# Fewer and larger DMAs, and a buffer region shared across phases, in a hybrid encoder layer

**Profiler page.** How to read it: one execution, slowest core, us unless ns; L and a number is a source line. 1 busy time by engine, 2 the same in 40 slices (tenths; PEclk the granted TensorE clock), 3 DMA queues, 4 the chain that set the end, 5 groups by cost and what they waited for, 6 DMA issues and landing times. The chain is left out here.

```text
span 1466.1 us, 22912 instructions; the slowest of 8 cores (1451.9 to 1466.1 us)
## 1 busy us (share of the span) xinstructions
PE 1133.3 (77%) x6768; PEld 536.0 (37%) x6768; DVE 791.1 (54%) x1406; ACT 684.9 (47%) x1157; POOL 450.6 (31%) x570
## 2 busy tenths in 40 slices
PE   0449977942557799889429999999971689999996
PEld 0224433411324444334204444445430234444443
DVE  1887868311653488785102333323330468888875
ACT  1414333401424411885115666666655356666654
POOL 6122312218977511110202323333303012222221
PEclk9979988975889999999759999999995799999998
DMA  9555785679992355455375857786518944544431
GB/s 161 74 72 79 135 154 87 123 145 132 161 176 49 72 120 115 102 121 143 124 114 96 188 106 185 131 171 130 112 36 215 232 128 148 153 161 149 139 116 72
DMA packets 186939, 187.93 MB, mean 128 GB/s; under 512 B 74537, under 2 KB 166569, under 8 KB 184770
## 3 DMA queue, kind: packets, MB, share of 16 engines
q1 hardware_dynamic: 145202, 145.94, 41.3%
q0 software_dynamic: 41616, 40.52, 20.0%
HBM read 165.33 MB, written 60.51 MB: 154 GB/s over the span
## 5 line engine op out<-in xcount | busy, mean ns | idle before, releaser
L1173 ACT ACTIVATE sb_PT<-ps 128x512 bf16<-128x512 f32 (+3 forms) x256 | 138.1, 541 | 133.2 <-PE ps L1242 127.8
L358 PE MATMUL ps<-sb_xt,sb_wu 128*128 128x512 bf16 x768 | 172.3, 384 | 24.2 <-DVE sb_wu L406 20.9
L801 PE MATMUL ps<-sb_xn,sb_wq 128*128 128x512 bf16 (+1 forms) x800 | 179.2, 380 | 8.4 <-DVE sb_sg L930 4.4
L614 POOL TENSOR_TENSOR sb_MMr<-sb_II,sb_sc 128x896 bf16<-128x896 bf16 x64 | 109.2, 1708 | 236.4 <-PE ps L1284 236.4
L261 POOL DMA_DIRECT2D sb_xt<-xT x128 | 68.2, 600 | 187.2 <-PE ps L358 184.3
L1583 PE MATMUL ps<-sb_wgate,sb_h1T 128*128 128x512 bf16 x512 | 119.2, 387 | 7.2 <-DMA sb_wgate<-w_gate 5.9
L1235 PE MATMUL ps<-sb_BT,sb_KT 64*128 64x384 bf16 (+5 forms) x288 | 97.7, 343 | 34.3 <-DMA sb_tab<-g_d 33.8
L1583 PE MATMUL ps<-sb_wout,sb_msT 128*128 128x512 bf16 x512 | 118.7, 386 | 5.0 <-DMA sb_wout<-w_out 3.2
L358 PEld LDWEIGHTS ps<-sb_xt,sb_wu 128*128 128x128 bf16 x768 | 75.8, 99 | 119.7 <-issue 32.9
L614 POOL TENSOR_TENSOR sb_MM<-sb_II,sb_sc 128x896 bf16<-128x896 bf16 x64 | 108.6, 1761 | 24.2 <-PE ps L837 24.2
L801 PEld LDWEIGHTS ps<-sb_xn,sb_wq 128*128 128x128 bf16 x800 | 76.3, 99 | 101.8 <-issue 21.2
(11 more groups left out here) (170 smaller groups left out, 2138.3 us busy)
## 6 DMA issues: line engine op xcount, KB each, us to landing
sb_xt<-xT POOLq DMA_DIRECT2D x128, 128.0 KB, 7.2
sb_xr<-x_own SPq DMA_DIRECT2D x32, 512.0 KB, 5.2
out<-sb_et SPq DMA_DIRECT2D x32, 512.0 KB, 2.7
sb_TZ<-kk_d SPq DMA_DIRECT2D x128, 120.0 KB, 4.4
u_d<-sb_ut SPq DMA_DIRECT2D x16, 512.0 KB, 8.6
sb_U<-u_d SPq DMA_DIRECT2D x64, 128.0 KB, 11.9
sb_xn<-xTn POOLq DMA_DIRECT2D x64, 128.0 KB, 5.9
v_d<-sb_sv SPq DMA_DIRECT2D x34, 192.0 KB, 2.0
```

Source lines behind the costliest of these rows:

```text
L358: ins = q.matmul(B.f32(k), lhsT=wu[:, kt, c0 + ct * 128:c0 + (ct + 1) * 128], rhs=x[:, kt, :], start=(kt == 0), stop=(kt == 7))
L614: return q.tensor_tensor(out=MM[:].rearrange("p k (w c) -> p k w c", w=2), in0=II[:].rearrange("p (w c) -> p w c", w=2).unsqueeze(1).broad ...
L801: ins = q.matmul(B.f32(f)[:, 0:w], lhsT=wq[:, kt, w0 + i * 128:w0 + (i + 1) * 128], rhs=x[:, kt, 0:w], start=(kt == 0), stop=(kt == 7))
L1173: B.emptied(k, q.activation(out=PT[f % 8][0:F.K, 0:F.n], in_=B.f32(k)[0:F.K, 0:F.n], func=AF.Exp))
```

**Starting point.**

| what | value |
|---|---|
| time, median of 3 runs | 1466.71 us (1465.64 to 1467.66) |
| time of the profiled execution | 1467.77 us |
| span of its slowest core, which the rows show | 1466.1 us (cores: 1451.9 to 1466.1) |
| busy: PE / DVE / ACT / POOL | 1133.3 / 791.1 / 684.9 / 450.6 us |

**Reference program.**

```python
D_MODEL, BATCH, SEQ = 1024, 4, 8192
# per layer
hn = rms_norm(h, norm_pre[i])
proj = hn @ w_in[i]                                  # 1024 x 3072
u_s, z_s, q, k, v, z_n = jnp.split(proj, splits, axis=-1)     # 512 columns each
y_s = s5_bidirectional(u_s, ...)                     # 32 groups x 16 channels, 64 complex states
y_s = jax.nn.gelu(y_s.astype(hn.dtype))
y_s = y_s * jax.nn.sigmoid(y_s @ w_glu[i] + b_glu[i])
y_s = y_s * jax.nn.silu(z_s)
y_n = neighborhood_attention_2d(q, k, v, na_rpb[i]) * jax.nn.silu(z_n)   # 8 heads, window 8 x 16
mix = jnp.concatenate([y_s, y_n], axis=-1) @ w_out[i]
h = h + rms_norm(mix, norm_post[i])
e = rms_norm(p[i] @ w_ple[i], ple_norm[i])
h = h + jax.nn.sigmoid(h @ w_ple_gate[i]) * e
```

**Patch.** Loads that GpSimd issued as eight DMAs (or four, or two), one for each block of 128 rows, become one DMA with three dimensions: the x^T tiles of phase_a and phase_states, each weight matrix, and the p^T tiles.

A region R of 11,264 bf16 columns, and BT, live through the whole kernel. phase_a and phase_states keep small tiles in R. Near the end of phase_states SyncE loads into R and BT what the first head pair needs (v, then k and q). In phase_attend, once the third head pair is through, three of the four parts of y are loaded into them for phase_tail. In phase_states the second group of u is requested only when the first has landed. The score tables of a head pair have a semaphore for each head, and the stores of y are issued three groups earlier.

```diff
@@ phase_a
-        par = sbt(nc, st, "par", [128, 2, 2144], F32)
+        par = R[:, 0:8576].bitcast(F32).rearrange("p (d c) -> p d c", d=2)
...
-                for kt in range(8):
-                    d_xt[n % 3].start(q.dma_start(out=xt[n % 3][:, kt, :], in_=xsrc[:, kt, ORDER[n] * 512:(ORDER[n] + 1) * 512]))
+                d_xt[n % 3].start(q.dma_start(out=xt[n % 3][:], in_=xsrc[:, :, ORDER[n] * 512:(ORDER[n] + 1) * 512]))
...
-                    for kt in range(8):
-                        d_wu.start(q.dma_start(out=wu[:, kt, 0:512], in_=wsrc[:, kt, 0:512]))
+                    d_wu.start(q.dma_start(out=wu[:, :, 0:512], in_=wsrc[:, :, 0:512]))
...
@@ new
+def load_values(q, d, dr, V, p, strips=range(4)):
+    V = V.rearrange("p (t e) -> p t e", e=192)
+    vs = dr["v_d"].rearrange("t p e -> (t p) e").rearrange("(r a k) e -> k r a e", a=4, k=16)
+    for a in strips:
+        for kr in range(8):
+            nb = 9 if kr < 4 else 8
+            d.start(q.dma_start(out=V[kr * 16:kr * 16 + 16, a:4 * (nb - 1) + a + 1:4, :],
+                                in_=vs[:, kr:8 * (nb - 1) + kr + 1:8, a, 192 * p:192 * p + 192]))
...
@@ phase_states
-            for kt in range(8):
-                d_xn[b].start(q.dma_start(out=xn[b][:, kt, 0:w], in_=xsrc[:, kt, t0:t0 + w]))
+            d_xn[b].start(q.dma_start(out=xn[b][:, :, 0:w], in_=xsrc[:, :, t0:t0 + w]))
...
-                for kt in range(8):
-                    d_wq[nm].start(q.dma_start(out=wq[:, kt, wcol[nm]:wcol[nm] + 512],
-                                               in_=wsrc[:, kt, 1024 + wcol[nm]:1536 + wcol[nm]]))
+                d_wq[nm].start(q.dma_start(out=wq[:, :, wcol[nm]:wcol[nm] + 512],
+                                           in_=wsrc[:, :, 1024 + wcol[nm]:1536 + wcol[nm]]))
...
             load_u(e, q, 0)
+            d_U[0].wait(e, 15)
             load_u(e, q, 1)
...
             for i, f in enumerate(late):
                 store(e, q, f)
+                if f == ("q", 7, 1):
+                    B.wait_full(e, ("Z", 95))
+                    for x in fills:
+                        if x[0] == "v":
+                            d_sv[nv[x] % 3].wait(e, nv[x] // 3)
+                    load_values(q, first["v"], dr, R[:, 4352:11264], 0)
+                if f == ("zn", 7, 2):
+                    for x in fills:
+                        if x[0] in ("k", "q") and x[2] == 0:
+                            d_sg[ng[x] % 8].wait(e, ng[x] // 8)
+                    first["kq"].start(q.dma_start(out=R[:, 0:4352], in_=dr["k_d"][0]))
+                    first["kq"].start(q.dma_start(out=BT[:, 0:32, :].rearrange("p a b -> p (a b)"), in_=dr["q_d"][0]))
...
@@ phase_attend
+def gated_part(R, BT, ct):
+    x = (R[:, 0:4096], BT[:, 0:32, :].rearrange("p a b -> p (a b)"), R[:, 4352:8448])[ct]
+    return x.rearrange("p (j c) -> p j c", j=8)
...
         def sp_prog(q):
             e = c.sp.on(q)
-            load_kq(e, q, 0)
             for h in range(2):
                 load_tab(e, q, 0, h)
             load_tz(e, q, 0)
-            for a in range(4):
-                load_v(e, q, 0, a)
             load_tz(e, q, 1)
...
-                if g % 8 == 4 and g >= 8:
+                if g % 8 == 1 and g >= 8:
                     store_y(e, q, g // 8 - 1)
+                if g == 28:
+                    B.wait_full(e, ("s", 191))
+                    wait_values(e, 191)
+                    d_y.wait(e, 23)
+                    for ct in range(3):
+                        d_yg[ct].start(q.dma_start(out=gated_part(R, BT, ct), in_=dr["y_d"][ct * 128:(ct + 1) * 128]))
...
-            e.wait_ge(d_tab[F.p % 2].sem, 16 * N_TAB * (F.p // 2 + 1))
+            e.wait_ge(d_tab[2 * (F.p % 2) + F.e].sem, 16 * N_TAB * (F.p // 2 + 1))
...
@@ phase_tail
-                for kt in range(n):
-                    d_w[key].start(q.dma_start(out=w[:, kt, :], in_=sv[:, kt, :]))
+                d_w[key].start(q.dma_start(out=w[:], in_=dr[nm].rearrange("(kt f) c -> f kt c", f=128)))
...
-            for kt in range(2):
-                d_pT[G % 2].start(q.dma_start(out=pT[G % 2][:, kt, :], in_=pdv[:, kt, 512 * G:512 * G + 512]))
+            d_pT[G % 2].start(q.dma_start(out=pT[G % 2][:], in_=pdv[:, :, 512 * G:512 * G + 512]))
...
+            d_yg[3].start(q.dma_start(out=ygT[3], in_=dr["y_d"][384:512]))
             d_bglu.start(q.dma_start(out=bglu[:], in_=dr["b_glu"]))
-            for ct in range(4):
-                d_yg[ct].start(q.dma_start(out=ygT[:, ct, :, :], in_=ysrc[:, ct, :, :]))
...
             e = c.act.on(q)
-            d_bglu.wait(e, 0)
             for ct in range(4):
                 d_yg[ct].wait(e, 0)
-                q.activation(out=ygT[:, ct, :, :], in_=ygT[:, ct, :, :], func=AF.Gelu_apprx_tanh).then_inc(s_yg, 1)
+                q.activation(out=ygT[ct], in_=ygT[ct], func=AF.Gelu_apprx_tanh).then_inc(s_yg, 1)
+            d_bglu.wait(e, 0)
```

More of the change, by code:

```diff
@@ L141, in ssm_power, with phase_a @@
     return row[i]
-def phase_a(c, BT, CfS, sc, AA, AB, identM, II):
+def phase_a(c, R, BT, CfS, sc, AA, AB, identM, II):
     nc, dr, B = c.nc, c.dr, c.banks
@@ L172, in phase_a @@
             sbt(nc, st, "s_" + n, [128, 32], F32) for n in ("lre", "lim", "nre", "den", "t1", "t2", "cre", "cim", "cin", "cip")]
-        m1 = sbt(nc, st, "m1", [128, 8, 144], F32)
+        m1 = R[:, 8576:10880].bitcast(F32).rearrange("p (g c) -> p g c", g=8)
         m2 = sbt(nc, st, "m2", [128, 8, 144], F32)
-        yi, yf = [m[:].rearrange("p a b -> p (a b)")[:, 0:NK * 32].rearrange("p (k g) -> p k g", g=32) for m in (m1, m2)]
+        yi, yf = [m.rearrange("p a b -> p (a b)")[:, 0:NK * 32].rearrange("p (k g) -> p k g", g=32) for m in (m1, m2[:])]
         yi = yi.bitcast(I32)
@@ L269, in pool_prog @@
                 if n == 0:
-                    for kt in range(8):
-                        d_wz.start(q.dma_start(out=wu[:, kt, 512:1024], in_=wsrc[:, kt, 512:1024]))
+                    d_wz.start(q.dma_start(out=wu[:, :, 512:1024], in_=wsrc[:, :, 512:1024]))
             for n in (13, 14, 15):
@@ L403, in scale_weights @@
             def scale_weights(d, c0):
-                e.wait_ge(d.sem, 128)
+                d.wait(e, 0)
                 for kt in range(8):
@@ L548, in sp_prog @@
             e = c.sp.on(q)
-            d_par.start(q.dma_start(out=par[:], in_=dr["ssm_par"].rearrange("d p c -> p d c")))
+            d_par.start(q.dma_start(out=par, in_=dr["ssm_par"].rearrange("d p c -> p d c")))
             d_cst.start(q.dma_start(out=cst[:], in_=dr["ssm_c"]))
@@ L617, in build_powers, with phase_states @@
         in1=sc[:, :, :, gd].rearrange("p w k -> p k w").unsqueeze(3).broadcast_to([128, 7, 2, 64]), op=ALU.mult)
-def phase_states(c, U, BT, sc, AA, AB, identM, II, ST):
+def load_values(q, d, dr, V, p, strips=range(4)):
[6 more added lines that the diff above has]
+                                in_=vs[:, kr:8 * (nb - 1) + kr + 1:8, a, 192 * p:192 * p + 192]))
+def phase_states(c, R, U, BT, sc, AA, AB, identM, II, ST, first):
     nc, dr, B = c.nc, c.dr, c.banks
     with ExitStack() as st:
-        U1 = [sbt(nc, st, "U1_%d" % i, [128, 8, 512], BF16) for i in range(2)]
+        U1 = [sbt(nc, st, "U1_0", [128, 8, 512], BF16)[:], R[:, 0:4096].rearrange("p (g c) -> p g c", g=8)]
         MM = [sbt(nc, st, "MM%d" % i, [128, 7, 128], BF16) for i in range(4)]
-        zb = [sbt(nc, st, "zb%d" % i, [128, 512], BF16) for i in range(4)]
+        zb = [R[:, 8704 + 512 * i:9216 + 512 * i] for i in range(4)]
         Zs = sbt(nc, st, "Zs", [128, 2, 32, 128], BF16)
@@ L707, in pool_prog @@
                 if g == 1:
-                    d_gt.start(q.dma_start(out=gt[:], in_=dr["gtab"]))
+                    d_gt.start(q.dma_start(out=gt, in_=dr["gtab"]))
                 if g == 2:
@@ L740, in sp_prog @@
                     d_gt.wait(e, 0)
-                    d_g.start(q.dma_start(out=dr["g_d"], in_=gt[:]))
+                    d_g.start(q.dma_start(out=dr["g_d"], in_=gt))
                 for f in fills_at(g):
@@ L906, in scale_weights @@
                 d_npre.wait(e, 0)
-                e.wait_ge(d_wq[nm].sem, 128)
+                d_wq[nm].wait(e, 0)
                 w0 = wcol[nm]
@@ L999, in score_fills, with phase_attend @@
     return out
-def phase_attend(c, U, CfS, sc, identM, II, ST, BT):
+def phase_attend(c, R, U, CfS, sc, identM, II, ST, BT, first, d_yg):
     nc, dr, B = c.nc, c.dr, c.banks
@@ L1016, in phase_attend @@
         zero = sbt(nc, st, "zero", [128, 512], BF16)
-        KT = many("KT", 2, [128, 4352], BF16)
+        KT = [R[:, 0:4352], sbt(nc, st, "KT1", [128, 4352], BF16)[:]]
         QT = [BT[:, 32 * i:32 * i + 32, :].rearrange("p a b -> p (a b)") for i in range(2)]
-        V = many("V", 2, [128, 36, 192], BF16)
+        Vf = [R[:, 4352:11264], sbt(nc, st, "V1", [128, 36 * 192], BF16)[:]]
+        V = [x.rearrange("p (t e) -> p t e", e=192) for x in Vf]
         tabI = many("tabI", 4, [128, 4, 512], BF16)
@@ L1027, in phase_attend @@
```

(44 more changed lines are left out.)

22 lines of the change are left out of this document (10 added, 12 removed).

**Effect.** The edit cost 0.57% of the run time.

| | before | after |
|---|---|---|
| time, median of 4 runs | 1466.54 us | 1477.09 us |
| ratio | 1 | 1.0057, 95% interval 1.0032 to 1.0083 |
| span of the slowest core in the profile | 1466.1 us | 1474.1 us |
| PE / DVE / ACT / POOL busy | 1133.3 / 791.1 / 684.9 / 450.6 us | 1134.0 / 784.9 / 685.0 / 338.5 us |

GpSimd is busy for 112 us less, and the kernel is no faster. The busy times in the table are of the slowest core of each profile (core 3 before, core 6 after).

A forecast was written before the change was run, and what follows sets the result against it. The prediction took TensorE to starve at the boundaries between four phases, on transfers and the engines issuing them, not on arithmetic. Gains of 11 + 6 + 4 + 9 + 9 + 1 = 40 us gave 1427 us, range 1402 to 1450.

The forecast's parts named there:

- GpSimd's issues at the second phase: Start of second phase: three GpSimd issues in place of 24 ahead of the first power matrices give about 11 us.
- 4 us from the later issues of GpSimd: Second phase: about 17 us of later issues leave GpSimd, counted as 4 us because DMA engines are 89% busy.
- The first u group alone: Start of second phase: loading the first u group alone shortens TensorE's 28.34 us wait, by perhaps 6 us.
- The start of the third phase: Value loads move before the boundary, holding back last stores by some 7 us; net gain about 9 us.
- The last phase: Three of four y loads, some 15 us of traffic, leave this stretch and Gelu starts sooner; counted 9 us.
- the chain through p^T: Last phase: the chain passes through the load of p^T, 43.72 us behind the weights.
- the sooner Gelu: Last phase: Gelu of the early-loaded y parts starts sooner; no size of its own within the 9 us.
- The start: Kernel's start: x^T and the parameters fill the DMA engines; a shorter issue gives 1 us.
- The rival that named 1475 us: GpSimd issues cost the same, DMA engines stay the limit, value loads delay last stores 15.05 us: 1475 us; slower, chance 0.04.
- Its first condition: GpSimd's issuing: a transfer of 1,024 rows costs it as much as eight of 128; no separate size or chance.

**Why the prediction was wrong.**

The prediction was 1427 us, a gain of 40 us; measured was 1477.09 us against 1466.54, a loss of 0.6%.

**The main cause.** Merging the loads costs more than it gives, at two places. (1) The first x^T tile, as one transfer of 1,024 rows, lands at 34.4 us instead of 24.3 us, and the whole kernel begins 10 us later. With the first loads alone back in pieces, the kernel took 0.9929 of the time before instead of 1.0057. With only the first tile whole and the loads behind it in pieces, it took 1.0048. (2) VectorE waits 22.8 us for two norm rows. With these two loads issued ahead of the slow load of 4-byte elements, and nothing else changed, the kernel took 0.9916. With both edits it took 0.9870. The shared region and the moved loads, without merging, took 0.9919; merging alone, without them, 1.0035 (0.9999 to 1.0072).

**GpSimd's issues at the second phase, predicted 11 us: right, and lost again.** The reading that 24 issues stand ahead of the first power matrices was right; the wait fell from 13.95 to 3.92 us. The step that failed is to carry this to the end of the kernel. What it freed ran into the next thing to come late, the norm rows. They are requested behind a slow load of 4-byte elements and land long after it. Counted from the first matmul on u, in us, medians of the eight cores:

| kernel | slow load requested | first norm row landed | VectorE has come to it |
|---|---|---|---|
| before | 0.2 | 52.0 | 54.4 |
| merging alone | 0.2 | 57.3 | 41.9 |
| region and moved loads alone | 9.1 | 46.9 | 54.4 |
| changed | 9.6 | 62.4 | 41.5 |

Before, the margin was 2 us, and on core 3 the row had landed at 391.6 us and was used at 393.3 us. This could be read beforehand, as could SyncE's issue of 39 us. Merging brings VectorE forward by 12 to 13 us and the rows not at all, and VectorE waits. The slow load itself does not take the same time everywhere: the row landed 51.8 us after it was requested before, 57.2 us with merging alone, 52.8 us in the changed kernel, and 38.0 us with held-back requests and no merging. That the merged loads beside it slow it is likely from this, but no run isolates it.

**4 us from the later issues of GpSimd: right by size, and lost in the same way.** Between the third and the 1,300th matmul TensorE waited 6.6 to 7.1 us for power matrices before and 1.8 to 2.8 us after (four cores), and the lag fell by 4.1 us. The norm rows took this too.

**The first u group alone, predicted 6 us: 1 us.** TensorE's wait for it went from 28.34 to 27.40 us. The second group, issued behind it, had hardly slowed it. The wait put between them moved SyncE's later requests back by 9 us against the phase's first matmul. Without merging there was no wait for the rows all the same; with merging the wait was 19.2 to 22.8 us over the eight cores, and 12.9 to 18.2 us with merging and no such hold. No run leaves out this hold alone.

**The start of the third phase, predicted a gain of 9 us: a loss of 4.5 us.** The prediction had seen that the 15 us of issuing move ahead of the last stores, and priced that at 7 us. This is the step that failed here: it cost 17 us. The last store of z_n was requested 12.0 us behind the last matmul of the second phase instead of 1.7 us, it was complete only after the loads of k and q, and the first score table was requested 24.3 us behind that matmul instead of 6.9 us. The wait of 13.6 us for the values went. TensorE waited 33.8 and 13.6 us before; after, it waited 38.6 us for the first table, 9.9 us for the second and 1.5 us for the T matrices. That the first wait did not grow by 17 us as well is due to the semaphore for each head, which the prediction did not count: 20 loads had to land and not 40, and the 40th landed 12.7 us after the 20th. With merging alone the waits were 33.8 and 13.2 us, so the loss belongs to the moved loads.

**The last phase, predicted 9 us: about 16 us.** Of these, 8.6 us come at its first matmul, because three of four parts of y lie ready and the Gelu begins at once, and the rest by its end. The prediction counted the chain through p^T as the price, which fell from 43.7 to 41.5 us only; the sooner Gelu, named beside it, was under-priced. Without merging 13 us of gain were there, with merging alone 3 us.

**The start, predicted a gain of 1 us: a loss of 10 us.** This is the step that turned the sign. The prediction reasoned that the DMA engines are the limit there and that the form of the load therefore hardly matters. But what the others load decides when this one tile is complete. The whole tile landed at 34.4 us; with nothing behind it at 20.9 us, without the parameters beside it at 27.0 us, with neither at 16.2 us. In pieces, with all the company, it had landed at 24.3 us. The Trainium skill, in DMA: Bandwidth & Descriptors, section Measured, advises transfers of 1 MiB and more for a higher rate. The numbers of that table in the Trainium skill are, it says, of a single core with the other core of its pair idle. Here all eight cores load at once, the whole tile took 14.6 us from its issue even without company, and what counted was the landing of the first tile and not the rate of all. The Trainium skill, in DMA: Bandwidth & Descriptors, section Queues, rings and completion order, says that an engine takes turns between queues packet by packet. The 7.4 us that the parameters, on another queue, cost the tile agree with that. Why the transfers on the same queue behind it cost it 13.5 us, and why eight pieces suffer less from the same company, is not settled.

**The rival that named 1475 us.** The prediction's strongest way to a slower kernel came within 2 us of the measured time, and this is luck. Its first condition did not hold: a transfer of 1,024 rows cost GpSimd 0.87 to 1.07 us and not the 4.4 us of eight DMAs of 128 rows. The delay of the last stores came about, but the two losses that decide, the first tile and the norm rows, are not in it.

**What stays open.** In phase_a the changed kernel lost another 10 us near 200 us, of which 6 had come back by the end of the phase: on core 3 VectorE waits 15.8 us for the stores of u instead of 7.0 us. At this place TensorE waited 16.2 to 17.4 us on four cores of the changed kernel and 4.0 to 12.8 us before. But it waited 4.0 to 17.3 us on the same cores of the kernel with the norm rows requested first, whose first phase is the same program, so a part of this loss may be chance. The semaphore for each head, the earlier stores of y and the early loads of y were not undone one by one.

**What to carry to other kernels.**

Before counting on an engine's saved time, look up when the other inputs of the next stage land: where the margin is 2 us, little more than 2 us can be gained. A load of single 4-byte elements belongs at the end of its queue's requests, since the next request behind it can be held up for 40 us. Requests put ahead of a phase's last stores delay its end and all that the next phase asks for: here by 17 us, for a wait of 13.6 us saved. Merge the loads that nobody waits for; for the first tile, on which everything hangs, keep pieces, or let it load before the others are issued.

**What the runs showed of the hardware.**

A DMA of 1,024 rows cost GpSimd 0.87 to 1.07 us to issue, one of 128 rows 0.53 to 0.88 us (x^T tiles on core 3, medians 0.87 and 0.57 us): with eight times the rows the cost did not double. With the start over, the first whole x^T tile landed 11.3 us after its issue began, and its eight pieces 9.1 us after the first one was issued, although the pieces took 4.3 us to issue. Later whole tiles of phase_a took 10.4 to 18.6 us.

The first request on SyncE's queue behind the load of 4,352 single elements took 35 to 42 us to issue in the kernel before, with merging alone and in the changed kernel (all cores), and 31.5 to 33.1 us without merging and with held-back requests. Ahead of it, two requests took 2.69 us together.

From 230 to 315 us TensorE's granted clock was 0.80 or 0.81 on six of the eight cores in the profile of the kernel without merging, and 0.81 and 0.79 on two cores in that of the kernel with the norm rows requested first. On all other cores and in the other kernels' profiles it was 0.88 to 0.96 there. In the first of these profiles, five of the six cores (those with all matmuls recorded in both) lost 6.6 to 15.2 us on the kernel before between the first matmul and the last of phase_a, while a core at 0.95 gained 3.0 us.
